# Prompt attention in descending block order, with the causal mask added by GpSimd to the forget sums

### What does this kernel compute?

```python
f_cum = jnp.cumsum(logf, axis=1).transpose(0, 2, 1)
def block(args):
    i, q_i, f_i = args
    sc = jnp.einsum('bqhd,bkhd->bhqk', q_i, k).astype(jnp.float32) * scale
    sc = sc + (f_i[..., :, None] - f_cum[..., None, :])
    q_pos = i * Q_BLOCK + jnp.arange(Q_BLOCK)
    sc = jnp.where(k_pos[None, :] <= q_pos[:, None], sc, -jnp.inf)
    p = jax.nn.softmax(sc, axis=-1).astype(v.dtype)
    return jnp.einsum('bhqk,bkhd->bqhd', p, v)
```

### What was edited?

The blocks of a pair run from the longest (7) to the shortest (0). The mask of block 7 is added by TensorE to the forget sums in PSUM, before ScalarE copies them. The mask of each later block is added by GpSimd to that block's columns of `NEGF`, in place, when VectorE has read `NEGF` for the step before; VectorE waits for it (`f_masked`). The two mask products that ended each step's scores are gone. The value groups are spread over the steps in another way (12, 16, 18 and 18 per pair before, 14, 17, 17 and 16 now). In the first 8 steps GpSimd's key products stand between its masks.

```diff
-BLOCKS = (7, 0, 6, 1, 5, 2, 4, 3)
+BLOCKS = tuple(range(NB - 1, -1, -1))
...
-VALUE_SPREAD = [0] * 2 + [2, 2, 2, 2] * 5 + [3, 3, 2] * 3
+VALUE_SPREAD = [0, 0, 2, 2, 2, 2, 3, 3] + [1, 1, 2, 2, 2, 3, 3, 3] * 2 + [1, 1, 2, 2, 2, 2, 3, 3]
...
                     for c0 in (0, 512):
                         for r, part in enumerate((FHI, FLO)):
-                            mm = pe.matmul(GF[e][:, c0:c0 + 512], IMR[0:HB, 0, h:h + 1].to_broadcast([HB, P]),
-                                           part[:, c0:c0 + 512], start=r == 0, stop=r == 1)
-                    mm.then_inc(s_done, 1)
+                            pe.matmul(GF[e][:, c0:c0 + 512], IMR[0:HB, 0, h:h + 1].to_broadcast([HB, P]),
+                                      part[:, c0:c0 + 512], start=r == 0, stop=r == 1 and c0 == 0)
+                    pe.matmul(GF[e][:, TP - P:TP], IMR[:, 0], IMR[:, 1], start=False, stop=True).then_inc(s_done, 1)
...
-                            pe.matmul(GF[e][:, c0:c1], q[rows, block], kk[rows, c0:c1], start=r == 0,
-                                      stop=r == 2 and c1 < n)
-                for e in range(2):
-                    pe.matmul(GF[e][:, n - P:n], IMR[:, 0], IMR[:, 1], start=False, stop=True).then_inc(s_done, 1)
+                            mm = pe.matmul(GF[e][:, c0:c1], q[rows, block], kk[rows, c0:c1], start=r == 0, stop=r == 2)
+                            if r == 2 and c1 == n:
+                                mm.then_inc(s_done, 1)
...
                     if step == 0:
                         dve.wait_ge(s_free[e], x)
+                    else:
+                        dve.wait_ge(f_masked, 2 * (k - j - 1) + e + 1)
...
+            def block_masked(k):
+                x, qb = item_of(k), BLOCKS[k % NB]
+                for e in range(2):
+                    pool.wait_ge(s_free[e], x)
+                    block = NEGF[e][:, qb * P:(qb + 1) * P]
+                    TT(block, block, CON[:, C_MASK], ALU.add).then_inc(f_masked, 1)
+
             batches_peak(0, B - 1)
-            for g in range(K_FIRST, GROUPS):
-                key_products(g)
-            batches_peak(B - 1, B)
+            for k in range(STEPS):
+                if k % NB:
+                    block_masked(k)
+                if k < K_LATE:
+                    key_products(K_FIRST + k)
+                if k == LAST_MAX:
+                    batches_peak(B - 1, B)
```

More of the change, by code:

```diff
@@ L571, in trunk @@
         inv_ready = sem("inv_ready")
+        f_masked = sem("f_masked")
         h_hi = sem("h_hi")
```

### What did one profiled run look like?

The page is one execution under the profiler, slowest core; times in us unless marked ns, Lnnn a source line. Parts: engine busy times, 40 slices in busy tenths (PEclk is TensorE's granted clock), DMA queues, the critical chain, the costliest instruction groups (busy, mean ns, idle before and its releaser), DMA issues.

```text
span 2755.8 us, 41412 instructions
## 1 busy us (share of the span) xinstructions
PE 2596.1 (94%) x16810; PEld 2472.9 (90%) x16810; DVE 1233.2 (45%) x1495; ACT 669.5 (24%) x942; POOL 876.9 (32%) x550
## 2 busy tenths in 40 slices
PE   5999978999999999999998999889999999999996
PEld 4999954559999999999997998779999999999996
DVE  5988875442533333333337200462533333333336
ACT  4311244441411111111114212221321111111112
POOL 2766631002333333333332211232233333333330
PEclk9999978999999999999999999889999999999998
DMA  3877878982111111111111212513111111111111
GB/s 140 298 275 254 285 273 301 314 295 102 42 43 46 46 46 46 46 46 46 46 52 62 80 40 70 139 66 111 37 50 50 48 46 46 46 46 46 46 41 62
DMA packets 123878, 287.10 MB, mean 104 GB/s; under 512 B 20181, under 2 KB 24150, under 8 KB 123258
## 3 DMA queue, kind: packets, MB, share of 16 engines
q1 hardware_dynamic: 86746, 170.86, 17.6%
q10 hardware_dynamic: 36736, 113.72, 13.6%
q0 software_dynamic: 288, 1.05, 0.1%
HBM read 263.38 MB, written 22.18 MB: 104 GB/s over the span
## 4 chain that ended last, share of the span: by engine, by line
PE 79%; DVE 9%; issue 3%; DMA 3%; ACT 3%; SPq 1%; POOL 0%; ACTq 0%; POOLq 0%; DVEq 0%
PE G L755 66%; PE G L805 2%; DVE KTMP L1886 2%; PE G L843 2%; PE M L970 2%; PE G L1117 1%; DVE XT L1869 1%; DMA XT<-in_ck 1%; SPq L637 1%; PE G L1011 1%; PE M L1062 1%; PE G L1039 1%; DVE QT L1830 1%; DVE XT L1973 1%; DMA XT<-x_scr 0%
## 5 line engine op out<-in xcount | busy, mean ns | idle before, releaser
L2359 POOL TENSOR_TENSOR WLO<-WRAW,WHI 128x1024 fp32r<-128x1024 f32 x192 | 465.9, 2432 | 1313.6 <-ACT WHI L1637 833.9
L755 PE MATMUL G<-HHI,WHI 128*128 128x344 f32 x3312 | 709.3, 323 | 12.5 <-DVE XT L1943 4.0
L755 PE MATMUL G<-HLO,WHI 128*128 128x344 f32 x3312 | 707.0, 322 | 0.0
L755 PE MATMUL G<-HHI,WLO 128*128 128x344 f32 x3312 | 702.5, 321 | 0.0
L755 PEld LDWEIGHTS G<-HHI,WHI 128*128 128x128 f32 x3312 | 560.6, 189 | 15.6 <-issue 12.4
L755 PEld LDWEIGHTS G<-HLO,WHI 128*128 128x128 f32 x3312 | 564.3, 190 | 0.0
L755 PEld LDWEIGHTS G<-HHI,WLO 128*128 128x128 f32 x3312 | 555.4, 189 | 0.0
L2103 DVE TENSOR_TENSOR XT<-XT,G 128x1032 f32<-128x1032 f32 x172 | 211.5, 1229 | 350.4 <-PE G L755 334.3
L1637 ACT ACTIVATE WHI<-WRAW 128x1024 fp32r<-128x1024 f32 x108 | 112.3, 1055 | 494.0 <-PE G L755 494.0
L755 PE MATMUL G<-HIDH,WHI 128*128 128x344 f32 x960 | 204.4, 321 | 0.0
L755 PE MATMUL G<-HIDL,WHI 128*128 128x344 f32 x960 | 202.9, 320 | 0.0
(11 more groups left out here) (331 smaller groups left out, 2785.5 us busy)
## 6 DMA issues: line engine op xcount, KB each, us to landing
WRAW<-in_w ACTq DMA_DIRECT2D x192, 512.0 KB, 3.6
XT<-in_ck SPq DMA_DIRECT2D x256, 256.0 KB, 4.8
HF<-in_cv SPq DMA_DIRECT2D x176, 256.0 KB, 4.5
XT<-in_cv SPq DMA_DIRECT2D x80, 256.0 KB, 4.4
XT<-in_xp SPq DMA_DIRECT2D x2, 4096.0 KB, 16.7
x_scr<-XT SPq DMA_DIRECT2D x1, 4128.0 KB, 12.2
XT<-x_scr SPq DMA_DIRECT2D x1, 4128.0 KB, 13.6
out_y<-XT SPq DMA_DIRECT2D x2, 1376.0 KB, 5.4
```

The costliest lines, as they stand in the source:

```text
L755: mm = pe.matmul(out[:, c], w, x[:, c * TC:(c + 1) * TC], start=first and n == 0, stop=last and n == 2)
L2359: TT(WLO[:, s], WRAW[:, s], WHI[:, s].bitcast(F32), ALU.subtract).then_inc(w_lo, 1)
```

### What were the times without the change?

| | |
|---|---|
| time, median of 3 | 2765.08 us (2759.27 to 2765.19) |
| profiled execution | 2757.63 us, span 2755.8 us |
| busy in the span | PE 94%, PEld 90%, DVE 45%, ACT 24%, POOL 32% |
| granted TensorE clock, mean | 0.966 |
| prompt attention | about 366 to 617 us of the span |

### What did the forecast say?

The prediction took TensorE and the transfers to bound prompt attention together. Mask products removed (-12), pair starts (+5) and the last step's tail (+2) summed to -5 us, giving 2760 us, range 2749 to 2772.

### Faster or slower?

Change in run time: +0.68%.

| | before | after |
|---|---|---|
| time, median of 8 | 2761.11 us (2753.85 to 2765.19) | 2779.74 us (2771.71 to 2786.77) |
| ratio | | 1.0068, 95% interval 1.005 to 1.0087 |
| profiled execution | 2757.63 us, span 2755.8 | 2786.77 us, span 2784.5 |

The change makes the kernel slower, by 18.6 us. The profiled execution of after is the longest of its eight, 7 us over the median, so its trace shows about 29 us between the two spans where the medians differ by 19. Before the change, eight runs have a median of 2761.11 us; the three that the prediction started from had 2765.08, so its base was 4 us high.

What follows compares the result with a forecast made beforehand.

Steps and rivals of the forecast that it cites:

- The mask products off TensorE give 12.3 us: Two mask products of a step, 0.44 us together, removed in 28 of 32 steps: 12.3 us of TensorE.
- a tenth of room: Prompt attention, 500 to 560 us: DMA share 0.90 leaves the transfers about a tenth to meet what TensorE gives up.
- The start of a pair costs 5 us in all: At head pair boundaries, forget-sum copies lose cover behind the shortest block: 1.5 to 2 us each, 5 in all.
- the copies of the forget sums that lose their cover: Start of a pair: copies of 1.02 + 1.85 us, hidden before behind transposes and values, get some 1.2 us of cover.
- Two more value groups in the first pair help: First head pair: taking two more value groups there helps; no separate size given.
- 1 to 2 us of tail for the values in the last step: End of the stage: the last values now fall in the last step, adding 1 to 2 us.
- GpSimd's adds cost nothing: Small mask adds are free on GpSimd, idle from 500 to 560 us; in the first pair they follow key products.
- The strongest other way: Short blocks ask 2 or 3 value groups each, slots run dry each pair, 3 to 5 us; 2775 us; slower 0.17.
- -12 + 5 + 2 = -5 us: Whole kernel: mask products' gain, pair-start loss and last-step tail summed to -5 us, predicting 2760 us.

### Why was the prediction wrong?

The main cause of the measured outcome is the order of the blocks together with the spread of the value groups. A long block is one that sees many keys; a value group is 1 MB of cached values, the spread says how many of them each step multiplies, and each waits in one of five slots (three in the first pair) until then. With order and spread alone, and the masks left on TensorE, the kernel took 2782.86 us against 2760.12, which is the whole loss and more. The changed kernel lost 18.6 us. The larger part of the loss goes through the transfers of the cached values, which had little room before (314 GB/s and a DMA share of 0.90 over 500 to 560 us; the highest 20 us had 383). The old order, a long block beside a short one with two or three groups each, takes them at a fairly even rate. With the long blocks first, the transfers of the kernel with order and spread alone stood at 159 GB/s while TensorE was busy with these, and then could not keep up at 375 to 387 GB/s while the short ones asked for 2 or 3 MB each. The slots were full in the long blocks: the queue that issues the loads waited for TensorE to free one for 37.4 us in all between 480 and 600 us, the longest time 10.4, where it had been 23.6 and 7.5. What was not loaded then was lost. TensorE's idle time of the stage grew by 12.9 us, and its waits for values by 11.1 (7.9 to 19.0). Halving the value traffic brought the loss of order and spread from 22.7 to 9.2 us, so roughly 60% of it hangs on the traffic. No run with more slots was made, so what they would give back is not shown.

Point by point:

- *The mask products off TensorE give 12.3 us.* The size was wrong. Left out of the old order, with nothing in their place, they gave 4.7 us (1.7 to 9.4): TensorE did 11.0 us less in the stage, and its waits for values grew from 14.6 to 23.2 us. The prediction had said that the transfers leave about a tenth of room, and then still booked the whole sum.
- *The start of a pair costs 5 us in all.* The order alone cost 12.2 us. That is its price as a whole; what the start of a pair has of it was not taken apart. The sum priced only the copies of the forget sums that lose their cover, and took the rate at which the values are asked for as unchanged. TensorE's weight loads waited 25.3 us for values with the order alone, for 14.6 before.
- *Two more value groups in the first pair help.* They did not. With order and spread new the first pair took 76.9 us for 70.8; with the order alone, and the old 12 groups, it took 76.3. The weight loads' waits for values in that pair were 14.6 and 11.4 us, for 2.9 before.
- *1 to 2 us of tail for the values in the last step.* Between the two spreads in the new order it is 5.9 us, since the batch's mask, its sum and the samples' softmax follow the last value product in series. Against the kernel before it is 3.5 us (14.6 for 11.1 from the last read of scores to the projection). In all the new spread cost about 10.5 us beyond the order.
- *GpSimd's adds cost nothing.* No cost is shown, though not because there was no wait. In the changed kernel, in the second step of the second pair, a mask stood 8.4 us behind the maximum over the partitions. With all masks on VectorE that wait was gone and the time stayed (2779.16 us for 2779.74): TensorE had waited 5.0 us for values in the same gap. VectorE paid for it with 12.8 us more of busy time in the stage, so a small cost of GpSimd's adds is not excluded.
- *The strongest other way: slots that run dry in the short blocks, 2775 us.* This was the right mechanism for the larger part of the loss, given as the less likely one, and 2775 is near the measured 2779.74. That is in part luck: it named no cost of the last step beyond 1 to 2 us, and that the loads stand still in the long blocks is not in it. The step of the prediction that failed is the sum, -12 + 5 + 2 = -5 us, where the change measured +18.6: it added a gain and losses read from TensorE's busy time, in a stage where the next limit, the transfers, was by its own reading 10% away, and did not work out how many MB each half of a pair asks for in its time. The gain was nearer 5 than 12 us, and the order and spread cost 22.7 us where it had 7.

The gain of moving the masks, within the new order, is 2782.86 - 2779.74 = 3.1 us, with intervals of the ratios that overlap (1.0058 to 1.0113 and 1.005 to 1.0087), so it is not shown to differ from none. What makes up the 9.2 us that stay with half the traffic is open but for the end of the stage, some 3.5 us in the traces (14.0 for 10.5).

### What carries over to other kernels?

Where a stage streams data past a computation and the transfers are busy for 90% of it, an order that is uneven in time costs even if the totals are the same: set the megabytes that each few steps ask for against the time these steps take, before counting what is saved on the engine. Work taken off the busiest engine is worth little beyond the distance to the next limit: here 11.0 us less of TensorE's work gave 4.7. A stream's last use should not stand in the last step if a chain of small operations follows it.

### What did the runs show of the hardware?

- TensorE's clock fell behind its waits for values, at the start of a pair. In the changed kernel the spreading product of 512 columns took 0.62 us at a granted clock of 0.52 to 0.53, behind waits of 1.63 and 3.69 us in one pair and 2.26 us in the next; it took 0.39 us before. Behind a wait of 2.89 us at the third start it took 0.39 us still, and the clock fell only after it (0.77 on the mean over the 7.4 us of that start). In the kernel with order and spread alone it took 0.39 us at all three starts. The Trainium skill, in "TensorE: Matmul & The Clock Gate", Part 1, "What's actually happening", says that throttled is the default and activity releases it; the traces agree.
- GpSimd's maximum over the partitions has a record of 0.40 us, and 8.40 us pass before the next instruction on that engine starts; at its other use in the changed kernel it is 0.52 and 7.11 us. Both idle times are put down to "issue", that is, to nothing that the profile shows. I take them as part of the instruction.
- Over 20 us the transfers reached 387 GB/s in the kernel with order and spread alone, 390 with the order alone, and 383 before.
